# Order of the sample batches' key transposes in the memory attention of both layers

## The chip, the cores and the metric

One core of a Trainium2 chip runs one launch of the program. The metric is the device time of that launch in microseconds (us), the median of several executions. The engines are named as in the profile: PE (TensorE, matrix products and transposes), DVE (VectorE), ACT (ScalarE), POOL (GpSimd) and SP (SyncE); the last two mainly issue transfers here.

## What is computed

One step of a hybrid decoder with two layers (a state-space layer, then a dilated sliding-window attention layer), for one prompt of 512 tokens and for eight sample batches of 4 tokens each, side by side. In each layer the mixer is followed by an attention over a memory and by a SwiGLU. The part around the change is the memory attention, four heads of width 256 over 256 memory rows:

```python
def mem_attn(h, mk, mv, w_q, q_g, w_o):
    bt, L, _ = h.shape
    q = rms_norm((h @ w_q).reshape(bt, L, MEM_HEADS, MEM_HEAD_DIM), q_g)
    s = jnp.einsum('blhd,bmhd->bhlm', q, mk.astype(q.dtype)).astype(jnp.float32) * MEM_HEAD_DIM ** -0.5
    p = jax.nn.softmax(s, axis=-1)
    o = jnp.einsum('bhlm,bmhd->blhd', p.astype(mv.dtype), mv)
    return o.astype(h.dtype).reshape(bt, L, MEM_HEADS * MEM_HEAD_DIM) @ w_o
```

The prompt's keys and values are made from a memory input in the same launch. Each of the eight sample batches has its own cached keys and values, 1 MB of each per batch and layer, which come from the chip's memory.

## The kernel before

Each engine runs one instruction list, written out by hand in the order in which it is to work; semaphores tie the lists together. Whatever PE writes goes to PSUM, which has eight banks. A planner (`item`, L115) deals the banks out in turn, in the order in which PE fills them; `fill` (L170) makes PE wait until the bank's last content has been read out, which the reader signals through `free` (L184). So a piece of PE work waits for whoever reads the piece eight banks before it.

The memory attention is planned in `plan_memattn` (L285) and runs in `pe_memattn` (L2021), `a_memattn` (L2156) and `v_memattn` (L2231), once in each layer. After the query projections and norms (up to L2247) it runs one loop over heads h = 0 to 4, in which pieces of three heads overlap. On PE a turn of the loop has these pieces:

- the prompt's scores of head h, first half (four products of two row tiles, L2056, one bank),
- for h of 1 and more the turned weights of head h-1: eight transposes of the softmax weights (L2106, two banks),
- the scores of head h, second half (L2056, one bank),
- the outputs of head h-1 (L2124, two banks).

Between these pieces stand the sample batches' keys. A batch b is sixteen transposes of its cached keys (L2077, four tiles of one bank each) and behind them the sample scores of batch b-1 (sixteen products with 32 columns, L2067, one bank). The table `KEYS` says, for each head, which batches stand behind the first half of the scores, which behind the second half and which behind the outputs. All three engines and the planner read the same table. At the end come the samples' softmax, the cached values (L2089) and the output projection (L1763), which runs through a split of its weights into two parts (L1966 on ACT, L1972 on DVE).

On the other engines: DVE takes the maximum of a half of the scores (L2282), scales it (L647), copies tiles 0 and 2 of a batch out of PSUM (L2299), reads the sample scores of the batch before (L2289, L2292), normalises a head's weights (L2278), copies half of the turned weights (L2263) and takes the low part of the outputs (L2269). ACT does the exps of a half of the scores (L2190), which free that half's bank, copies tiles 1 and 3 of a batch (L2202), the other half of the turned weights (L2180) and the high part of the outputs (L2185). Ahead of the first maximum DVE still has to finish the norms of head 3 (L663, L2247) and to clear and fill the samples' queries (L2257, L2259).

The cached keys and values come in through five slots (`NCK`). POOL issues their sixteen loads in each layer in order (`sp_cache`, L1997, the issue at L2019): the load that reuses a slot waits until the batch that was in it has been transposed, and the last three loads wait until the first three values have been used.

Of the kernel before, what the change touches and what calls it, by code (L numbers as in the profile page):

```python
# [43 lines left out]
def hybrid_step(nc, a, o):  # L44

    with ExitStack() as ctx:
# [68 lines left out]
        def item(*key):  # L115

            while turn_of[0] % 8 in held:
                turn_of[0] += 1
            bank = turn_of[0] % 8
            turn_of[0] += 1  # L120
            items[key] = newest[0] = bank + 8 * uses[bank]
            uses[bank] += 1
# [154 lines left out]
        def plan_keys(l, b):  # L277
            for i in range(4):
                item("skT", l, b, i)
            if b >= 1:  # L280
                item("ssT", l, b - 1)

        KEYS = (((0,), (1, 2), ()), ((3,), (4,), (5,)), ((6,), (7,), ()), ((), (), ()))

        def plan_memattn(l):  # L285
            for h in range(MH):
# [11 lines left out]
            for h in range(MH + 1):  # L298
                if h < MH:
                    item("ms", l, h, 0)  # L300
                    for nb in KEYS[h][0]:
                        plan_keys(l, nb)
# [3 lines left out]
                if h < MH:  # L306
                    item("ms", l, h, 1)
                    for nb in KEYS[h][1]:
                        plan_keys(l, nb)
# [5 lines left out]
                if h < MH:  # L315
                    for nb in KEYS[h][2]:
                        plan_keys(l, nb)
# [1703 lines left out]
        def pe_memattn(pe, l):  # L2021
# [29 lines left out]
            def scores(h, q):  # L2051
                pe.wait_ge(S("qn_ready"), MH * l + h + 1)
                b = fill(pe, ("ms", l, h, q))
                for c in range(2):
                    for d in range(2):
                        ins = t.matmul(b[:, 256 * c:256 * c + 256], qT[:, 2 * h + d, tsl(2 * q + c)],  # L2056
                                       mKT[:, l, 2 * h + d, :], start=(d == 0), stop=(d == 1))
                filled(("ms", l, h, q), ins)
# [12 lines left out]
            def sample_keys(nb):  # L2071
                ck_ready(pe, l, nb)
                for i in range(4):
                    b = fill(pe, ("skT", l, nb, i))
                    for q in range(4):
                        f, c = 2 * i + q // 2, q % 2
                        ins = t.transpose(b[:, P * q:P * q + P], ck[:, nb % NCK, c, P * f:P * f + P], ident[:])  # L2077
                    filled(("skT", l, nb, i), ins)
                if nb >= 1:
                    sample_scores(nb - 1)  # L2080
# [14 lines left out]
            for h in range(MH + 1):  # L2095
                if h < MH:
                    scores(h, 0)
                    for nb in KEYS[h][0]:
                        sample_keys(nb)
# [8 lines left out]
                if h < MH:  # L2108
                    scores(h, 1)
                    for nb in KEYS[h][1]:  # L2110
                        sample_keys(nb)
# [15 lines left out]
                if h < MH:  # L2127
                    for nb in KEYS[h][2]:
                        sample_keys(nb)
# [1268 lines left out]
```

## Time and profile before

| | us |
|---|---|
| median of three executions | 2027.8 (2027.68 to 2029.68) |
| the profiled execution | 2028.73 |
| its span in the profile | 2026.8 |
| PE busy in it | 1864.1 (92%) |
| DVE busy | 1047.6 (52%) |
| ACT busy | 738.3 (36%) |

The times of the rows are those of the one profiled execution, counted from the start of its span. The memory attention's loop over heads lies at 372 to 458 us in layer 0 and at 1478 to 1564 us in layer 1. A timeline row has the start, the length, the engine, the line of the kernel, the operation with its output and input, the number of instructions merged into the row and, in square brackets, how long the engine was idle before it and on whom it waited. The granted clock (PEclk) is a share of TensorE's full speed.

### The profile page before, as it was taken

How to read it: one execution, taken by the hardware profiler on the slowest of the kernel's cores; microseconds unless marked ns; L12 is line 12 of the kernel's file. 1: busy time of each engine (PE TensorE's matmuls, PEld its weight loads, DVE VectorE, ACT ScalarE, POOL GpSimd, SP SyncE). 2: the span in 40 equal slices, each digit the busy share in tenths (PEclk: the TensorE clock that was granted, in tenths of full speed). 3: DMA queues.
4: the chain of work that ended last, by engine and by line, in shares of the span. 5: the costliest groups of instructions: out<-in, count | busy, mean ns of one | idle time of the engine just before them, and what ended most of it. 6: DMA issues, size and time to landing. Idle time of an engine off the chain costs nothing.

```text
span 2026.8 us, 35552 instructions
## 1 busy us (share of the span) xinstructions
PE 1864.1 (92%) x15078; PEld 1723.9 (85%) x15078; DVE 1047.6 (52%) x1724; ACT 738.3 (36%) x1193; POOL 165.2 (8%) x212
## 2 busy tenths in 40 slices
PE   6786999879999999999999988877997999999998
PEld 5676999749999999999998976725974999999998
DVE  6999565654434345237887148512564443344422
ACT  5244464332433333125444247401432343333311
POOL 2353000000000000002000100410000000000000
PEclk8998999999999999999999999978988999999999
DMA  7363355441422332221223322894143233223221
GB/s 184 108 104 62 115 167 187 146 146 43 125 83 83 85 110 65 86 71 52 74 73 112 104 80 74 258 236 145 63 156 115 72 103 97 83 83 98 86 86 45
DMA packets 222001, 216.07 MB, mean 107 GB/s; under 512 B 21612, under 2 KB 205240, under 8 KB 219832
## 3 DMA queue, kind: packets, MB, share of 16 engines
q1 hardware_dynamic: 203768, 140.65, 24.3%
q0 software_dynamic: 17120, 70.13, 10.9%
q10 hardware_dynamic: 992, 3.54, 0.5%
q8 instruction: 93, 1.52, 0.3%
q14 instruction: 28, 0.23, 0.0%
HBM read 198.26 MB, written 11.83 MB: 104 GB/s over the span
## 4 chain that ended last, share of the span: by engine, by line
PE 62%; DVE 8%; DMA 4%; ACT 2%; issue 1%; POOL 0%; DVEq 0%; ACTq 0%; SPq 0%; POOLq 0%
PE ps L1763 50%; PE ps L2573 3%; DVE arena L663 2%; PE ps L1493 1%; DMA arena<-in_cache_swa_v_dram 1%; DMA arena<-in_cache_mem_v_dram 1%; DVE arena L2815 1%; DMA ring<-in_cache_swa_v_dram 1%; PE ps L2912 1%; ACT arena L2845 1%; PE ps L2977 1%; DVE ring_r L2492 1%; PE ps L2562 1%; PE ps L2077 1%; PE ps L2514 1%
## 5 line engine op out<-in xcount | busy, mean ns | idle before, releaser
L1763 PE MATMUL ps<-h_ffn_r,w_parts_r 128*128 128x272 f32 x3328 | 557.3, 288 | 1.5 <-DVE w_parts_r L1756 1.5
L1763 PEld LDWEIGHTS ps<-h_ffn_r,w_parts_r 128*128 128x128 f32 x3328 | 469.9, 189 | 2.0 <-DVE w_parts_r L1756 1.9
L1763 PE MATMUL ps<-h_lo_r,w_parts_r 128*128 128x272 f32 x1920 | 379.9, 288 | 0.9 <-DVE act_lo_r L1855 0.9
L1763 PEld LDWEIGHTS ps<-h_lo_r,w_parts_r 128*128 128x128 f32 x1920 | 295.0, 188 | 1.4 <-DVE act_lo_r L1855 1.4
L1750 ACT ACTIVATE w_parts_r<-ring 128x2048 fp32r<-128x2048 f32 (+1 forms) x76 | 128.5, 1691 | 343.0 <-PE ps L1763 343.0
L1871 DVE TENSOR_TENSOR arena<-ps,rstd 128x272 f32<-128x272 f32 (+1 forms) x176 | 69.2, 436 | 286.4 <-PE ps L1763 286.4
L1756 DVE TENSOR_TENSOR w_parts_r<-ring,w_parts_r 128x2048 fp32r<-128x2048 f32 (+1 forms) x76 | 152.9, 2011 | 119.6 <-ACT w_parts_r L1750 118.9
L1763 PE MATMUL ps<-act_lo_r,w_parts_r 128*128 128x272 f32 x704 | 145.2, 288 | 0.0
L641 DVE TENSOR_TENSOR arena<-arena 128x32 f32<-128x32 f32 (+7 forms) x216 | 128.4, 607 | 21.9 <-ACT arena L2172 14.8
L1763 PE MATMUL ps<-h_hi_r,ring_r 128*128 128x272 f32 x640 | 135.1, 293 | 0.0
L663 DVE RECIPROCAL arena<-arena 128x544 f32<-128x544 f32 (+3 forms) x42 | 115.6, 2753 | 12.3 <-ACT arena L2162 7.6
L1763 PEld LDWEIGHTS ps<-act_lo_r,w_parts_r 128*128 128x128 f32 x704 | 110.5, 188 | 0.0
L1763 PEld LDWEIGHTS ps<-h_hi_r,ring_r 128*128 128x128 f32 x640 | 103.5, 194 | 0.0
L1828 ACT ACTIVATE arena<-arena 128x272 f32<-128x272 f32 x88 | 34.3, 432 | 160.2 <-DVE arena L1871 160.2
L1763 PE MATMUL ps<-h_hi_r,wq_hi_r 128*128 128x272 f32 x256 | 57.2, 306 | 14.3 <-DVE h_lo_r L1522 11.7
L1387 PE MATMUL ps<-ring,hT 128*128 128x256 f32 x256 | 61.1, 400 | 8.6 <-DMA ring<-in_mem_w_kv_dram 5.5
L1387 PEld LDWEIGHTS ps<-ring,hT 128*128 128x128 f32 x256 | 51.1, 202 | 17.0 <-issue 9.6
L1763 PE MATMUL ps<-x_hi_r,wo_hi_r 128*128 128x272 f32 x256 | 55.4, 299 | 7.7 <-DVE h_hi_r L2338 7.7
L1542 ACT ACTIVATE arena<-xT 128x544 f32<-128x544 f32 x40 | 26.0, 653 | 98.9 <-DVE xT L1503 82.1
L1763 PEld LDWEIGHTS ps<-h_hi_r,wq_hi_r 128*128 128x128 f32 x256 | 42.3, 196 | 16.3 <-issue 11.2
L1898 DVE TENSOR_TENSOR xT<-xT,ps 128x272 f32<-128x272 f32 x32 | 12.6, 434 | 82.5 <-PE ps L1763 82.5
L1763 PE MATMUL ps<-h_lo_r,wq_hi_r 128*128 128x272 f32 x256 | 54.9, 297 | 0.0
(434 smaller groups left out, 3528.5 us busy)
## 6 DMA issues: line engine op xcount, KB each, us to landing
ring<-in_ffn_w_in_dram SPq DMA_DIRECT2D x88, 512.0 KB, 5.0
ring<-in_ffn_w_out_dram SPq DMA_DIRECT2D x16, 1408.0 KB, 6.3
ring<-in_attn_w_qkv_dram SPq DMA_DIRECT2D x18, 1024.0 KB, 5.0
arena<-in_cache_mem_k_dram POOLq DMA_DIRECT2D x16, 1024.0 KB, 8.8
arena<-in_cache_mem_v_dram POOLq DMA_DIRECT2D x16, 1024.0 KB, 5.4
ring<-in_mem_w_kv_dram SPq DMA_DIRECT2D x12, 1024.0 KB, 5.8
ring<-in_mem_w_q_dram SPq DMA_DIRECT2D x8, 1024.0 KB, 5.9
ring<-in_mem_w_o_dram SPq DMA_DIRECT2D x8, 1024.0 KB, 5.1
```

The lines of the kernel that those rows point to most:

```text
L641: L.did(v.tensor_tensor(out, x, y, op), sem)
L663: L.did(v.reciprocal(out, x), sem)
L1387: ins = t.matmul(b[:, 256 * c:256 * c + 256], memT[:, k, P * c:P * c + P], w[:, k, :], start=(k == 0), stop=(k == KT - 1))
L1493: last = [nc.tensor.matmul(b[h][:, 0:HT], w[:, k, P * m:P * m + P], src[:, k, half(h)], start=(k == 0), stop=(k == kt - 1)) for h in range(2)]
L1542: L.did(nc.scalar.activation(squares(k, m), xT[:, m], ACT.Square), "sq_ready")
L1750: nc.scalar.activation(w_part(q, 0, key), w_raw(l, key), ACT.Copy).then_inc(S(f"w_hi{q % 2}"), 1)
L1756: nc.vector.tensor_tensor(w_part(q, 1, key), w_raw(l, key), w_part(q, 0, key).bitcast(F32), ALU.subtract) \
L1763: last = [t.matmul(outs[h], wp[:, k, cs], x[:, half(h)], start=start and n == 0, stop=stop and n == 2) for h in range(2)]
L1828: nc.scalar.activation(sgf[:, u, half(h)], sgf[:, u, half(h)], ACT.Silu).then_inc(S("gated"), 1)
L1871: nc.vector.tensor_tensor(sgf[:, u, h] if j < 2 else act[:, k, h], ps[:, m % 8, 0:HT], rstd[:, h], ALU.mult).then_inc(S(f"bank_free{m % 8} ...
L2077: ins = t.transpose(b[:, P * q:P * q + P], ck[:, nb % NCK, c, P * f:P * f + P], ident[:])
L2573: last = [t.matmul(b[i][:, 256 * c:256 * c + 256], x[:, k, tsl(2 * i + c)], y[:, k, :], start=(k == 0 and m == 0), stop=(k == KT - 1 and m ...
```

## The change

The table `KEYS` is written anew. It has four entries, one for each head; each holds the batches behind the first half of the scores, behind the second half and behind the outputs of the head before.

```diff
-        KEYS = (((0,), (1, 2), ()), ((3,), (4,), (5,)), ((6,), (7,), ()), ((), (), ()))
+        KEYS = (((0, 1), (2,), ()), ((3, 4), (5,), ()), ((6, 7), (), ()), ((), (), ()))
```

So batch 1 stands ahead of the second half of head 0's scores instead of behind it; batch 4 ahead of the turned weights of head 0 instead of behind the second half of head 1's scores; batch 5 ahead of the outputs of head 0 instead of behind them; batch 7 ahead of the turned weights of head 1 instead of behind the second half of head 2's scores. Batches 0, 2, 3 and 6 keep their places. Planner, PE, ACT and DVE all follow the table, in both layers. The state-space stage is not touched.

## Rows read from the trace of the kernel before

**Rows 1.** The page, section 4: the chain's shares of the span by engine.
```profile
PE 62%; DVE 8%; DMA 4%; ACT 2%; issue 1%; POOL 0%; DVEq 0%; ACTq 0%; SPq 0%; POOLq 0%
```

**Rows 2.** Timeline of PE, layer 0, the start of the loop over heads.
```profile
372.46 1.89 PE L2056 MATMUL ps<-mKT,arena 128*128 128x256 f32 x8
...
377.66 1.04 PE L2077 MATMUL ps<-ident,arena 128*128 128x128 f32 x8
383.33 1.97 PE L2077 MATMUL ps<-ident,arena 128*128 128x128 f32 x8 [4.63 <-ACT arena L2190]
385.23 1.94 PE L2067 MATMUL ps<-arena 128*32 128x256 f32 x16
387.10 2.58 PE L2077 MATMUL ps<-ident,arena 128*128 128x128 f32 x16
...
390.60 1.99 PE L2056 MATMUL ps<-mKT,arena 128*128 128x256 f32 x8
```

**Rows 3.** Timeline of DVE, layer 0.
```profile
381.34 0.68 DVE L2282 TENSOR_REDUCE arena<-ps 128x2 f32<-128x512 f32 x1
...
392.64 0.69 DVE L2282 TENSOR_REDUCE arena<-ps 128x2 f32<-128x512 f32 x1 [1.47 <-PE ps L2056]
...
393.85 1.14 DVE L2278 TENSOR_SCALAR arena<-arena 128x256 f32<-128x256 f32 x4
394.90 1.28 DVE L2299 COPY arena<-ps 128x512 f32<-128x512 f32 x2
...
421.70 0.69 DVE L2269 TENSOR_TENSOR h_hi_r<-ps,x_hi_r 128x512 fp32r<-128x512 f32 x1 [1.02 <-ACT x_hi_r L2185]
```

**Rows 4.** Timeline of ACT, layer 0.
```profile
382.26 0.47 ACT L2190 ACTIVATE arena<-ps,arena 128x256 f32<-128x256 f32 x1 [6.54 <-DVE arena L647]
...
421.07 0.60 ACT L2185 ACTIVATE x_hi_r<-ps 128x512 fp32r<-128x512 f32 x1 [1.12 <-PE ps L2124]
```

**Rows 5.** Timeline of PE, layer 0, the later part of the stage.
```profile
395.28 1.09 PE L2106 MATMUL ps<-ident,arena 128*128 128x128 f32 x8
...
420.96 1.07 PE L2067 MATMUL ps<-arena 128*32 128x256 f32 x16
...
428.62 1.31 PE L2106 MATMUL ps<-ident,arena 128*128 128x128 f32 x8 [4.66 <-DVE arena L2278]
...
457.71 0.82 PE L1763 MATMUL ps<-x_hi_r,wo_hi_r 128*128 128x272 f32 x2 [3.85 <-DVE h_hi_r L2338]
```

**Rows 6.** Timeline of PE, layer 1: the same two idle stretches.
```profile
1488.73 1.97 PE L2077 MATMUL ps<-ident,arena 128*128 128x128 f32 x8 [3.27 <-ACT arena L2190]
...
1534.27 1.97 PE L2106 MATMUL ps<-ident,arena 128*128 128x128 f32 x8 [4.66 <-DVE arena L2278]
```

**Rows 7.** Chain that ended last, layer 1: start us, us, what.
```profile
1496.33 1.93 PE ps L2056 x8
...
1502.02 1.73 PE ps L2056 x8
1503.75 1.75 PE ps L2077 x16
1505.50 1.00 PE ps L2067 x16
```

**Rows 8.** Busy time by stretches, layer 0: stretch, length, five engines, PEclk, DMA, GB/s.
```profile
383.30:388.40 5.10, 5.07 (x30) 3.47 (x31) 2.65 (x7) 2.95 (x8) 0.72 (x1) 0.50 0.27 61
388.40:391.00 2.60, 2.60 (x30) 1.82 (x29) 1.49 (x3) 1.19 (x2) 0.72 (x1) 1.00 0.71 290
...
429.00:437.00 8.00, 8.00 (x33) 5.02 (x35) 1.94 (x5) 3.51 (x7) 0.00 (x0) 0.79 0.00 0
```

**Rows 9.** Timeline of POOL, layer 0: the last three loads of cached values.
```profile
438.11 2.44 POOL L2019 DMA_DIRECT2D arena<-in_cache_mem_v_dram  x3 [20.69 <-PE ps L2089]
```

**Rows 10.** Busy time by stretches, layer 1.
```profile
1528.00:1536.00 8.00, 3.34 (x16) 2.81 (x15) 5.93 (x15) 1.62 (x6) 0.00 (x0) 0.74 0.01 3
1536.00:1545.00 9.00, 9.00 (x60) 5.31 (x62) 3.24 (x5) 4.39 (x8) 0.72 (x1) 0.85 0.00 1
```

## The prediction

> **What bounds the kernel now.** I read the page's chain first: 62% of what ended last is TensorE (PE) work [rows 1]. An edit of order can therefore gain only where PE stands still, and loses where it leaves PE less to do ahead of a stop that comes anyway. So I next read PE's timeline over the memory attention of layer 0 (369 to 458 us) and asked where the idle stretches are and what ends them.
>
> The first is the one that the edit touches. PE runs the first half of head 0's scores (372.46), the key transposes of batch 0, the second half of the scores and, from 377.66, the first eight transposes of batch 1, up to 378.70 us; then it waits 4.63 us for ScalarE (ACT) L2190 [rows 2]. L2190 is the exp of the first half of the scores, and it frees a PSUM bank: one bank for scores, four for batch 0, one for scores, two for batch 1 make eight, so the third tile of batch 1 needs the first half's own. That exp starts at 382.26, right behind VectorE's (DVE's) maximum of 381.34, and DVE has the norms of head 3 and the clearing of a buffer ahead of that, none of which depends on the order edited here [rows 3, 4]. The second stretch, 4.66 us before 428.62, waits for the softmax weights of head 2 (DVE L2278); 3.85 us before the projection at 457.71 wait for DVE L2338 [rows 5]. Between 383.33 and 422 us PE has no gap: the weights of head 0, say, are ready at 393.85 + 1.14 = 394.99, before PE turns them at 395.28 [rows 3, 5]. Layer 1 repeats the pattern, with 3.27 us of waiting at 1488.73 and 4.66 us at 1534.27 [rows 6].
>
> **The change part by part.** It moves four batches in PE's, ACT's and DVE's order together: batch 1 ahead of the second half of head 0's scores, batch 4 ahead of the turned weights of head 0, batch 5 ahead of the outputs of head 0, batch 7 ahead of the turned weights of head 1. Nothing is added or removed, and PSUM banks still go round in turn.
>
> *Batch 1.* PE will meet scores (one bank), batch 0 (four) and three tiles of batch 1 (three), and stop at the fourth tile, which needs the first scores' bank. The release is the same exp, so PE restarts at the same 383.33. Ahead of the stop it no longer does the second half of the scores, and does one tile more. After the restart it therefore owes eight score products more and four transposes fewer. Eight score products last 1.73 us at full clock behind transposes and 1.93 behind the sample products; sixteen transposes last 1.75, so four last 0.44 [rows 7]. Net 1.73 - 0.44 = **1.29 us** per layer. With the dearer neighbour it would be 1.93 - 0.44 = 1.49, as the moved scores now follow sample products; I take 1.29, because the first scores of head 2 lose that same neighbour (they follow outputs instead of batch 5). PE's idle stretch grows by as much, from 4.63 to about 5.9 us in layer 0 and from 3.27 to 4.6 in layer 1.
>
> The granted clock is 0.50 (1.2 GHz) from 383.3 to 388.4, then 1.00 (2.4 GHz) [rows 8]. Restart and gapless work are the same after the change, so I leave the rise where it is: part of the moved scores is run at half speed, and as much of what followed is run at full speed instead. The sum stays 1.29.
>
> In that slow stretch PE ran only transposes and 32-column sample products, and the clock rose nonetheless [rows 2, 8]. The Trainium skill (TensorE: Matmul & The Clock Gate, Part 4) says that transposes don't count as busy in the same way for the clock gate. By that rule the score products, which will stand in the stretch, would bring the rise sooner (a rival, below); these rows speak against it.
>
> *What DVE and ACT owe for batch 1.* A wait moves: on DVE the copy of batch 0's sample scores will stand ahead of the maximum of the second half. DVE waits there for PE with that maximum, the copies of batch 2 and all else queued behind it. Who needs them: the second half's bank is wanted by the second tile of batch 3, which PE reaches 1.75 (batch 2) + 1.00 (sample products) + 1.73 (scores) + 0.44 = 4.9 us after those scores end; the maximum 0.69, two exps of 0.47 and some 0.5 between them are 2.1 us [rows 3, 4, 7]. Covered by 2.8 us.
>
> *Batches 4, 5 and 7.* Ahead of the turned weights PE will have one batch more, 1.75 + 1.00 us of cover for the weights; but PE doesn't wait there now, so there is nothing to gain. The cost to fear is banks. The tightest is the fourth tile of batch 4, which takes the bank of batch 3's first tile: PE gets there 1.75 + 1.00 + 3 x 0.44 = 4.07 us after the scores of head 1 end (390.60 + 1.99 = 392.59), while DVE, from the same point, does maximum, four L2278 and the first copy behind them, which ends half of 1.28 after 394.90, thus 2.95 us after 392.59 [rows 2, 3, 7]. Slack 1.1 us; were it gone, PE would wait for what is missing. Batch 7 has the same place one head later. I cost the three moves at nothing, bounds -0.2 (a group of products with a cheaper neighbour, 1.93 - 1.73) and +0.5 us per layer (half the slack missed).
>
> *Queues.* POOL issues the cache loads in order, each behind the read of the batch five places before it, so a load that leaves 1 us later or 2.5 us sooner is still five batches ahead of its use, and worth nothing. The last three loads leave together at 438.11, when the first values have been used [rows 9]; they move with PE, and so does SP's weight load behind DVE's split.
>
> *Does the delay reach the end?* The second idle stretch could swallow it if DVE's chain there started from something fixed. It doesn't: the outputs of head 1 are followed on PE by sample products at 420.96; ACT's copy of those outputs starts at 421.07 after a wait for PE (L2124), DVE's subtraction at 421.70 after a wait for that copy, and behind it on DVE stand the sample maximum, a memset and the weights that PE awaits at 428.62 [rows 3 to 5]. So the delay is passed on whole, and through the last values' loads to the projection.
>
> *Sum.* 2 x 1.29 = 2.6 us, bounds 2 x (1.29 - 0.2) = 2.2 and 2 x (1.49 + 0.5) = 4.0. The profiled execution took 2028.73 us (2026.8 of span and 1.9 around it), so 2031.3 against itself; it lies 0.9 above the median of 2027.8, and against the median the forecast is **2030.4 us**, 0.13% slower. About 0.2% (4.1 us) is what a measurement of this kernel can tell from no change.
>
> **The rivals.**
> *The clock rises too late (slower).* Place: the restart behind the longer first idle stretch. If the rise comes one slow stretch of the seen length (5.1 us at 0.50) later in one of the two layers, half of it, 2.55 us, is lost on top: 2.6 + 2.55 = 5.2, **2033.0 us**. It decides where the clock hasn't risen before the first scores of head 1. For it: the idle stretch grows by a quarter and more, and at the second idle stretch the lower clock lies differently in the two layers although the work is the same (0.79 over 429 to 437; 0.74 and 0.85 over 1528 to 1545), so its moments aren't tied to the work alone [rows 8, 10]. Against: after the restart PE works without a gap as before.
> *The delay is absorbed.* If DVE's chain in the second idle stretch had slack to PE, the stage would end where it does: **2027.8 us**. Against it: DVE's and ACT's rows there each begin after a wait that PE's outputs end [rows 3, 4].
> *The second slow stretch misses the work.* In layer 0 the clock behind 428.62 was low for 8 x 0.21 / 0.5 = 3.4 us, 1.7 lost; in layer 1 for 9 x 0.15 / 0.5 = 2.7 us behind 1536 and the 1.7 from 1534.27 to there, 2.2 lost [rows 5, 6, 8, 10]. Shifted by 1.3 us the work could miss it: up to 3.9 us gained, 2.6 - 3.9 = -1.3, **2026.5 us**. Both layers would have to be lucky.
> *The scores bring the clock up at once.* With score products in the slow stretch the rise could come up to 5.1 us sooner, 2.55 us back in each layer: 2.6 - 5.1 = -2.5, **2025.3 us** [rows 8]. The rule of the clock gate page named above points this way. Against it: the rise at 388.4 came without any such product [rows 2].
>
> **How the numbers follow.** Forecast 0.66, late clock 0.15, absorbed 0.11, second stretch missed 0.05, scores raise the clock 0.03. The range takes in the bounds 2.2 to 4.0, the absorbed case and the late clock: 2027.5 to 2033.1 leaves out the last two and the worse part of the first rival. Slower by over 0.2% (above 2031.9): the late clock and a tail of 0.06 of the forecast, 0.21. Faster by over 0.2% (under 2023.7): beyond every case, 0.03. Within: 0.76.
>
> **What would show it.** In the changed trace PE's first idle stretch in layer 0 should begin near 377.4 and end near 383.3 on ACT L2190, with four transposes behind it; the scores of head 1 should start 8.5 to 8.7 us after that restart (now 390.60 - 383.33 = 7.3); no gap on PE up to head 1's outputs; the wait for L2278 still 4.7 us; the stage, first scores to projection (457.71 - 372.46 = 85.3 us), about 1.3 longer. The prediction is wrong if PE waits before batch 4's fourth tile or before the outputs, if the granted clock stays at 0.50 for over 6 us of work after the restart, or if the stage doesn't grow.

## The result and the profile after

The changed kernel takes 2032.2 us against 2028.0 us, medians of 20 executions each: ratio 1.0021, 95% interval 1.0014 to 1.0029, which is 4.2 us more (2.8 to 5.9). The forecast was 2030.4 us, 2.6 us more, in a range of 2027.5 to 2033.1. Executions of one and the same kernel spread over some 6 to 10 us here, so a median says little below 1.5 us; the stretches of the profile say more, and the reading goes by them.

The profiled execution took 2034.16 us, with a span of 2032.2. Timeline of PE in the changed kernel, layer 0, the start of the loop over heads (columns as in [rows 2]):

```profile
374.66 3.05 PE L2056 MATMUL ps<-mKT,arena 128*128 128x256 f32 x8
377.55 3.22 PE L2077 MATMUL ps<-ident,arena 128*128 128x128 f32 x28
385.58 1.12 PE L2077 MATMUL ps<-ident,arena 128*128 128x128 f32 x4 [4.81 <-ACT arena L2190]
386.86 1.94 PE L2067 MATMUL ps<-arena 128*32 128x256 f32 x16 [0.17 <-issue]
388.73 2.93 PE L2056 MATMUL ps<-mKT,arena 128*128 128x256 f32 x8
391.50 1.91 PE L2077 MATMUL ps<-ident,arena 128*128 128x128 f32 x16
393.33 1.07 PE L2067 MATMUL ps<-arena 128*32 128x256 f32 x16
394.34 1.99 PE L2056 MATMUL ps<-mKT,arena 128*128 128x256 f32 x8
```

Ahead of the stop stand now 28 transposes (batch 0 and three tiles of batch 1) where there were scores and 24 transposes [rows 2]; the stop is ended by the same L2190, 10.92 us after the first scores against 10.87; behind it come four transposes, then the sample products, then the moved scores. In layer 0 the stop is 4.81 us and in layer 1 5.92, where the prediction had 5.9 and 4.6: which layer has the shorter stop depends on where the first scores run at the lower clock (3.05 us instead of 1.89 in layer 0 here; before the change it was layer 1) and PE so stops later; the restart doesn't move with it. The same timeline, layer 1:

```profile
1492.75 1.11 PE L2077 MATMUL ps<-ident,arena 128*128 128x128 f32 x4 [5.92 <-ACT arena L2190]
1494.03 1.93 PE L2067 MATMUL ps<-arena 128*32 128x256 f32 x16 [0.17 <-issue]
1495.90 2.31 PE L2056 MATMUL ps<-mKT,arena 128*128 128x256 f32 x8
...
1500.89 1.99 PE L2056 MATMUL ps<-mKT,arena 128*128 128x256 f32 x8
...
1538.80 1.97 PE L2106 MATMUL ps<-ident,arena 128*128 128x128 f32 x8 [4.66 <-DVE arena L2278]
```

The second idle stretch is 4.66 us long as before [rows 5, 6]: nothing was swallowed there.

Four marks on PE's timeline cut the stage in each layer: the first scores, the restart behind the first stop, the first scores of head 1, the turned weights of head 2 behind the second stop, and the first product of the projection. A table of the starts' differences, in us, layer 0 / layer 1, for this kernel and those of the experiments:

| kernel | scores to restart | to head 1's scores | to turned weights of head 2 | to projection | stage |
|---|---|---|---|---|---|
| before | 10.87 / 10.92 | 7.27 / 7.53 | 38.02 / 38.01 | 29.09 / 29.88 | 85.25 / 86.34 |
| after | 10.92 / 10.87 | 8.76 / 8.14 | 37.91 / 37.91 | 28.74 / 30.43 | 86.33 / 87.35 |
| e1, batch 1 only | 10.87 / 10.92 | 8.61 / 8.63 | 38.01 / 38.01 | 30.32 / 30.61 | 87.81 / 88.17 |
| e2, batches 4, 5, 7 only | 10.87 / 10.87 | 7.28 / 7.75 | 37.91 / 37.91 | 29.42 / 29.99 | 85.48 / 86.52 |
| e3, scores first | 10.92 / 10.92 | 9.00 / 7.46 | 38.01 / 38.01 | 30.17 / 29.42 | 88.10 / 85.81 |
| e4, queries cleared late | 8.29 / 8.29 | 9.11 / 9.58 | 38.01 / 38.00 | 29.84 / 30.43 | 85.25 / 86.30 |
| e5, doubled ahead | 10.86 / 10.87 | 6.81 / 6.78 | 38.01 / 38.01 | 29.47 / 29.95 | 85.15 / 85.61 |
| e6, doubled behind | 10.91 / 10.91 | 6.80 / 6.67 | 39.73 / 39.73 | 28.24 / 30.55 | 85.68 / 87.86 |
| e7, weights cleared late | 10.86 / 10.91 | 7.20 / 6.75 | 36.44 / 36.45 | 27.38 / 30.57 | 81.88 / 84.68 |
| e8, both clearings moved | 8.28 / 8.28 | 6.60 / 5.18 | 36.45 / 36.45 | 27.26 / 29.47 | 78.59 / 79.38 |
| e9, the change over e8 | 8.28 / 8.29 | 8.38 / 8.59 | 36.36 / 36.37 | 29.15 / 29.38 | 82.17 / 82.63 |
| e10, batches 4, 5, 7 over e8 | 8.28 / 8.28 | 6.52 / 6.80 | 36.36 / 36.36 | 27.26 / 29.64 | 78.42 / 81.08 |
| e11, the change again | 10.92 / 10.91 | 8.75 / 8.92 | 37.92 / 37.92 | 29.19 / 29.70 | 86.78 / 87.45 |

The first and third columns repeat to 0.06 us wherever nothing in them was edited. The second and fourth vary by up to 2.4 us, in the main with the granted clock. For the second column that can be taken out: with a mean granted clock c over a length of t, (1 - c) x t of it is time lost to the lower clock. That is exact only while PE works; a wait at the lower clock counts half. Busy time by stretches, from the restart to head 1's scores, the kernel before and then the one after:

```profile
383.33:390.60 7.27, 7.27 (x56) 4.92 (x56) 3.85 (x8) 4.11 (x10) 1.34 (x2) 0.65 0.44 146
1488.73:1496.26 7.53, 7.53 (x57) 5.18 (x57) 3.85 (x8) 4.11 (x10) 1.34 (x2) 0.63 0.40 139
```

```profile
385.58:394.34 8.76, 8.60 (x61) 5.76 (x61) 3.75 (x8) 3.61 (x10) 1.35 (x2) 0.71 0.36 122
1492.75:1500.89 8.14, 7.97 (x61) 5.32 (x61) 3.75 (x8) 3.61 (x10) 1.35 (x2) 0.76 0.39 129
```

Before: 7.27 x 0.65 = 4.73 and 7.53 x 0.63 = 4.74 us. After: 8.76 x 0.71 = 6.22 and 8.14 x 0.76 = 6.19. At full clock the edit costs 1.49 and 1.45 us there, **1.47 us** per layer, and the third column gives 0.10 back: 1.37 per layer, 2.7 us in all. The clock itself took 2.5 and 2.8 us before, 2.5 and 1.9 after.

### The profile page after: what moved, and what is told of

It is laid out like the page before. It is cut to its first block, busy times and chain, and to the rows that moved or that the text cites. A ratio compares the mean times of both kernels' runs of the same rounds, so it can differ in the third digit from the quotient of the medians.

```text
span 2032.2 us, 35552 instructions
## 1 busy us (share of the span) xinstructions
PE 1870.1 (92%) x15078; PEld 1727.7 (85%) x15078; DVE 1047.9 (52%) x1724; ACT 737.6 (36%) x1193; POOL 165.5 (8%) x212
## 4 chain that ended last, share of the span: by engine, by line
PE 62%; DVE 8%; DMA 4%; ACT 2%; issue 1%; POOL 0%; DVEq 0%; ACTq 0%; SPq 0%; POOLq 0%
PE ps L1763 50%; PE ps L2573 3%; DVE arena L663 2%; PE ps L1493 1%; DMA arena<-in_cache_swa_v_dram 1%; DMA arena<-in_cache_mem_v_dram 1%; DVE arena L2815 1%; PE ps L2912 1%; DMA ring<-in_cache_swa_v_dram 1%; ACT arena L2845 1%; DVE ring_r L2492 1%; PE ps L2977 1%; PE ps L2562 1%; PE ps L2056 1%; PE ps L2077 1%
## 5 line engine op out<-in xcount | busy, mean ns | idle before, releaser
L1387 PE MATMUL ps<-ring,hT 128*128 128x256 f32 x256 | 67.4, 429 | 9.7 <-DMA ring<-in_mem_w_kv_dram 6.1
L1387 PEld LDWEIGHTS ps<-ring,hT 128*128 128x128 f32 x256 | 55.4, 219 | 19.9 <-issue 10.2
L1763 PE MATMUL ps<-h_hi_r,wo_hi_r 128*128 128x272 f32 x256 | 54.7, 296 | 0.0
```

Of the source, the lines that this page charges most:

```text
L1387: ins = t.matmul(b[:, 256 * c:256 * c + 256], memT[:, k, P * c:P * c + P], w[:, k, :], start=(k == 0), stop=(k == KT - 1))
L1763: last = [t.matmul(outs[h], wp[:, k, cs], x[:, half(h)], start=start and n == 0, stop=stop and n == 2) for h in range(2)]
```

## The experiments

Each ratio is to executions of the kernel before made beside the run's own, with its 95% interval. 0.1% is 2.0 us.

**e1: batch 1 alone.**

```diff
-        KEYS = (((0,), (1, 2), ()), ((3,), (4,), (5,)), ((6,), (7,), ()), ((), (), ()))
+        KEYS = (((0, 1), (2,), ()), ((3,), (4,), (5,)), ((6,), (7,), ()), ((), (), ()))
```

> Only batch 1 is moved ahead of the second half of head 0's scores; batches 4, 5 and 7 stay where they were. Theory A (work that left the time before PE's stop is all of the cost): the stage from first scores to projection grows by 1.0 to 1.3 us in each layer, as with the whole change (85.25 to 86.33 us in layer 0, 86.34 to 87.35 in layer 1), and the median rises by 2.0 to 2.6 us over the kernel before. Theory B (batches 4, 5 and 7 carry part of the 4.2 us measured): the stage grows by less than 0.7 us per layer and the median by under 1.5 us.

Ratio 1.0026 (1.0013 to 1.0038). The stretch from the restart to head 1's scores is as long as with the whole change (8.61 and 8.63 us); the others are those of before, but for the last, which is at the long end of its spread in both layers. The stage grew by 2.6 and 1.8 us and the time by 5.3 us (2.6 to 7.7), both more than expected; the part that stands in the edited stretch, 1.3 and 1.1 us, lies where Theory A has it.

**e2: batches 4, 5 and 7 alone.**

```diff
+        KEYS = (((0,), (1, 2), ()), ((3, 4), (5,), ()), ((6, 7), (), ()), ((), (), ()))
```

> Batches 4, 5 and 7 are moved, batch 1 stays behind the second half of the scores. Theory A: the stage keeps its length to 0.3 us (85.25 us in layer 0, 86.34 in layer 1) and the median is that of before to 0.5 us. Theory B: the stage grows by 0.4 us or more per layer, the median by 1.5 us or more.

Ratio 1.0014 (1.0000 to 1.0027), 2.8 us more: by the time alone that is Theory B's side, with an interval that reaches down to nothing, and e1 and e2 together would make 8.1 us, twice what the whole change takes. The profile speaks for Theory A: restart and head 1's scores as before, to 0.22 us, and the stretch in which these batches stand is 0.10 us shorter in both layers. Stage +0.23 and +0.18. So the 2.8 us don't stand in the stage that was edited; in the profile these moves cost nothing, and e10, below, has the same by its time.

**e3: both halves of the scores ahead of batch 0.**

```diff
+        KEYS = (((), (0, 1, 2), ()), ((3,), (4,), (5,)), ((6,), (7,), ()), ((), (), ()))
```

> Batch 0 is moved behind the second half of head 0's scores too, so that both halves stand ahead of all transposes; all else as before. Eight banks still hold two halves, batch 0 and two tiles of batch 1 ahead of PE's stop, so PE does the same work before it. Theory A (only the side of the stop counts): stage and median as before, 0 to 0.3 us off. Rival (the order of pieces as such costs, by neighbours or by DVE's order): the stage changes by 0.5 us or more in either direction.

Ratio 1.0009 (0.9997 to 1.0021). The restart is where it was, but what follows isn't: 9.00 us in layer 0, 7.46 in layer 1. Timeline of PE, layer 0:

```profile
384.96 0.66 PE L2077 MATMUL ps<-ident,arena 128*128 128x128 f32 x4 [3.57 <-ACT arena L2190]
385.87 0.66 PE L2077 MATMUL ps<-ident,arena 128*128 128x128 f32 x4 [0.26 <-ACT arena L2190]
387.15 1.93 PE L2067 MATMUL ps<-arena 128*32 128x256 f32 x16 [0.63 <-ACT arena L2202]
```

On ACT the exps of both halves now stand ahead of its copies of batch 0, and the sample products wait for the second of these copies (L2202): 2.19 us from restart to sample products in both layers, where before they began 1.90 us behind the restart [rows 2]. Without the clock's part the stretch is 9.00 x 0.62 = 5.6 and 7.46 x 0.77 = 5.7 us, 0.9 above before, and 0.5 to 0.6 above the old order where PE restarts at full clock as it does here (e5, 6.81 x 0.75 = 5.1); the rest of the difference between the layers is the clock's. So not only the side of the stop counts: what ACT has to do between the release and the copies does too. The expectation was wrong in that.

**e4: the samples' queries cleared behind the first maximum.** On DVE the memset and the copy ahead of the first maximum move behind the copies of batch 0 (`queries()` holds the memset and the copy).

```diff
             scaled(MH - 1)
-            L.settle()
-            L.did(v.memset(qz, 0.0))
...
                 for nb in KEYS[h][0]:
                     sample_keys(nb)
+                if h == 0:
+                    queries()
```

> The order of before; on DVE the clearing of the samples' queries (1.76 us) and the copy behind it (0.29 us) stand behind the first maximum and the copies of batch 0 instead of ahead of them. Theory A (PE's stop ends when DVE's chain has reached the first maximum and ACT the first exp): the stop ends 2.0 us sooner, and the sample products then wait for the queries at most 0.5 us; the stage shrinks by 1.3 to 2.0 us per layer, the median by 2.6 to 4.0 us. Rival (the stop ends for another reason, or the clearing only moves the wait to the sample products): the stage shrinks by less than 0.5 us.

Ratio 0.9998 (0.9985 to 1.0011): no gain. Timeline of PE, layer 0:

```profile
380.92 1.13 PE L2077 MATMUL ps<-ident,arena 128*128 128x128 f32 x8 [2.05 <-ACT arena L2190]
383.84 1.93 PE L2067 MATMUL ps<-arena 128*32 128x256 f32 x16 [1.79 <-DVE arena L2261]
```

The stop ends 2.6 us sooner, as its cause demands, but the sample products then wait 1.79 us for the cleared queries (L2261 here is the copy L2259; not 0.5: the copies of batch 0, 1.28 us, stand ahead of the clearing on DVE). The two stretches together are 0.7 and 0.6 us shorter than before, and the last stretch, 0.8 and 0.6 us longer, takes that back. The rival's second half holds: the wait only moved.

**e5 and e6: eight score products done twice, ahead of the stop or behind it.** The second time they write the same bank anew, so only PE's time changes.

```diff
+                for rep in range(2 if (h, q) == (0, 1) else 1):
+                    for c in range(2):
+                        for d in range(2):
+                            ins = t.matmul(b[:, 256 * c:256 * c + 256], qT[:, 2 * h + d, tsl(2 * q + c)],
+                                           mKT[:, l, 2 * h + d, :], start=(d == 0), stop=(d == 1))
```

(e6 has `(1, 0)` in place of `(0, 1)`.)

> The order of before; PE makes the eight products of the second half of head 0's scores twice into the same bank, the second time over the first, so that the output is the same: 1.73 us more PE work ahead of the stop. Theory A (work ahead of the stop is free): PE's idle stretch shrinks by 1.7 us, from 4.63 to about 2.9 in layer 0; the restart lies 10.9 us after the first scores and the scores of head 1 7.3 to 7.7 us after the restart, as before. Rival (PE work costs its time wherever it stands): the restart or the scores of head 1 come 1.7 us later.

> The order of before; PE makes the eight products of the first half of head 1's scores twice, the first piece of scores behind the restart. Theory A (work behind the stop is paid in full): the time from the restart to the turned weights of head 2, 45.3 to 45.5 us before, grows by 1.7 us in each layer, and the wait for L2278 ahead of them stays 4.7 us. Rival (the second idle stretch swallows it): the wait for L2278 shrinks to about 2.9 us and the time from the restart to the turned weights stays.

One execution each. In e5 the stop shrinks to 2.90 us in both layers, the restart stays, and nothing behind it grows: 1.73 us of PE work for nothing. The 6.81 and 6.78 us behind the restart are even less than the 7.3 to 7.7 expected: PE restarts at full clock there, and the lower clock takes 1.7 us instead of 2.5 and 2.8. In e6 the third stretch grows from 38.01 to 39.73, by exactly 1.72 us, in both layers, and the second stop stays. Timeline of PE in e6, layer 0 (the kernel's lines stand one later here):

```profile
391.96 3.72 PE L2057 MATMUL ps<-mKT,arena 128*128 128x256 f32 x16
...
431.69 1.97 PE L2107 MATMUL ps<-ident,arena 128*128 128x128 f32 x8 [4.66 <-DVE arena L2279]
```

The expected sum from the restart to the turned weights grew by 1.2 and 0.9 us only, since the part ahead of the doubled products was 6.80 and 6.67 us in this execution, shorter than before; the edit stands behind that part.

**e7: the samples' weights cleared late.** On DVE the memset behind the samples' maximum moves behind the turned weights of head 2.

```diff
                     turned_weights(h - 1)
+                if h == MH - 1:
+                    L.did(v.memset(pz, 0.0))
                 largest(h, 1)
...
                     L.ts(st[:, 8:9], st[:, 10:11], -SC, None, ALU.mult, sem="snmx_ready")
-                    L.did(v.memset(pz, 0.0))
```

> The order of before; on DVE the clearing of the samples' weights (1.76 us, line 2330) moves from ahead of the maximum of head 3's first half to behind the turned weights of head 2, where DVE idles 3.2 us. Theory A (the second idle stretch is DVE's chain alone): the wait for L2278 in the second idle stretch falls from 4.66 to about 2.9 us, the stage is 1.2 to 1.8 us shorter in each layer and the median 2.4 to 3.6 us lower. Rival (something else ends last there): the wait is over 4 us still, and the median within 1 us of before.

Ratio 0.9989 (0.9979 to 1.0000), 2.2 us less, just short of the 2.4 to 3.6 expected; the stage is 3.4 and 1.7 us shorter. The second stop falls from 4.66 to 3.10 us, not to the expected 2.9, and the third stretch by 1.57 us in both layers, of the 1.76 us that the memset takes. The stop still ends on DVE's L2278: it is DVE's chain that PE waits for there.

**e8: both clearings moved.** As e7, and POOL clears the queries when PE has done the norms of head 3, ahead of its next cache load; DVE only waits for that, behind its first maximum.

```diff
+                if n == NCK:
+                    m = items[("mn", l, MH - 1, 1)]
+                    sp.wait_ge(S(f"bank_full{m % 8}"), m // 8 + 1)
+                    nc.gpsimd.memset(qz, 0.0).then_inc(S("qz_zero"), 1)
...
                 largest(h, 0)
+                if h == 0:
+                    L.need("qz_zero", l + 1)
+                    L.did(v.tensor_copy(own(qz), qT[:, :, SEQ:].rearrange("p f (b t) -> p f b t", b=DB)), "qz_ready")
```

> As the run before, and the clearing of the samples' queries is done by POOL when the norms of head 3 have left PE, so that DVE has only the first maximum, then the 0.29 us copy, ahead of its copies for batch 0. Theory A: PE's first stop ends 2.0 us sooner (8.9 us or less after the first scores instead of 10.9), the sample products don't wait for the queries, and the stage is 2.5 to 3.8 us shorter than before in each layer; median 5 to 7.5 us lower. Rival (POOL's clearing is late, or the gain falls to the lower clock): the stage gains no more than the run before.

Ratio 0.9946 (0.9932 to 0.9959), 11 us less than before, more than expected. POOL's memset takes 1.80 us, 371.62 to 373.42, and is done long before DVE wants it. The restart comes 8.28 us behind the first scores, the sample products 1.28 us behind the restart. The stage is 6.7 and 7.0 us shorter: 2.6 in the first stretch, 1.6 in the third, the rest where the clock acts. In layer 1 the clock stayed at full from the restart to head 1's scores. Timeline of PE in layer 1 (PE's and ACT's lines stand four later in e8 to e10: L2081 is L2077, L2071 is L2067, L2194 is L2190), and then busy time by stretches for both layers (the clock is the third number from the end):

```profile
1477.86 1.09 PE L2081 MATMUL ps<-ident,arena 128*128 128x128 f32 x8 [2.04 <-ACT arena L2194]
1479.14 1.07 PE L2071 MATMUL ps<-arena 128*32 128x256 f32 x16 [0.19 <-issue]
```

```profile
379.67:386.27 6.60, 6.45 (x56) 4.25 (x57) 4.04 (x8) 4.11 (x10) 1.34 (x2) 0.74 0.52 176
1477.86:1483.04 5.18, 4.99 (x56) 3.50 (x56) 4.05 (x8) 4.11 (x10) 1.34 (x2) 1.00 0.58 186
```

**e9 and e10: the changed table over e8, whole and without batch 1.**

```diff
-        KEYS = (((0,), (1, 2), ()), ((3,), (4,), (5,)), ((6,), (7,), ()), ((), (), ()))
+        KEYS = (((0, 1), (2,), ()), ((3, 4), (5,), ()), ((6, 7), (), ()), ((), (), ()))
```

(e10: `((0,), (1, 2), ())` as the first entry.)

> The whole change laid over the kernel with both clearings moved, in which PE's first stop lasts 2.0 us instead of 4.6. Theory A (the moved scores leave the time ahead of the stop and are paid behind it, whatever the stop's length): the restart stays 8.3 us after the first scores, the time from there to head 1's scores grows by 1.1 to 1.4 us per layer against the same kernel with the old order, the time from head 1's scores to head 2's turned weights shrinks by 0.1; the median is 2.4 to 4 us above that kernel. Rival (the longer idle stretch costs through the clock): with the stop near 3.3 us and the clock lower more often, the growth is 2 us or more per layer and the median 5 us or more above.

> Only batches 4, 5 and 7 moved, over the kernel with both clearings moved. Theory A: restart and head 1's scores as in that kernel, the time from head 1's scores to head 2's turned weights 0.1 us shorter in each layer; median equal to 1 us. Rival (these moves cost through banks or ACT): 0.3 us or more longer.

e10: ratio 0.9941 (0.9924 to 0.9958) to the kernel before, as e8, and the third stretch 0.09 us shorter. e9: ratio 0.9968 (0.9954 to 0.9982): over this kernel the change costs some 5 us (medians of 2021.2 against 2016.5 in e10), near the size that the rival had. From restart to head 1's scores it takes 8.38 and 8.59 us against 6.52 and 6.80 in e10, 1.8 us more in each layer, above Theory A's 1.1 to 1.4. Busy time by stretches for e9 and for e10, and then PE's timeline in e9, layer 0:

```profile
381.01:389.39 8.38, 7.75 (x61) 5.19 (x61) 3.96 (x8) 3.62 (x10) 1.35 (x2) 0.80 0.42 136
1482.53:1491.12 8.59, 7.96 (x60) 5.52 (x60) 3.95 (x8) 3.60 (x10) 1.34 (x2) 0.80 0.42 154
```

```profile
381.89:388.41 6.52, 6.52 (x56) 4.19 (x56) 4.05 (x8) 4.11 (x10) 1.34 (x2) 0.74 0.51 178
1479.96:1486.76 6.80, 6.61 (x56) 4.72 (x56) 4.05 (x8) 4.11 (x10) 1.34 (x2) 0.75 0.56 198
```

```profile
381.01 0.66 PE L2081 MATMUL ps<-ident,arena 128*128 128x128 f32 x4 [3.34 <-ACT arena L2194]
382.30 1.93 PE L2071 MATMUL ps<-arena 128*32 128x256 f32 x16 [0.63 <-ACT arena L2206]
```

But the clock isn't why: it took 8.38 x 0.20 = 1.7 and 8.59 x 0.20 = 1.7 us in e9, 6.52 x 0.26 = 1.7 and 6.80 x 0.25 = 1.7 in e10. The 1.8 us are the moved scores (1.93 behind sample products) less 0.15 for batch 2's transposes, which now follow scores (1.75) instead of sample products (1.90), with nothing off for the four transposes spared, because ACT's copies hold the sample products back to 1.29 us behind the restart anyway (1.31 and 1.28 in e10): where PE restarts at full clock the four transposes are soon done and it waits 0.63 us for ACT (L2206 here is the copy L2202). Against e8, whose layer 1 lost nothing to the clock, the difference there is larger by that. So Theory A had the cause with too small a size, and the rival nearly the size without the cause.

**e11: the change again.** No edit.

> The whole change once more, for two further samples of each stretch. Theory A: first scores to restart 10.9 us, restart to head 1's scores 8.1 to 8.8, from there to head 2's turned weights 37.9, the median 2 to 4 us over before. Rival (part of the cost lies outside the memory attention): the stretches outside it, 372 to 375, 1018 to 1023 and 462.5 to 463.1 us in the profiles so far, lie above these.

Ratio 1.0020 (1.0009 to 1.0032). The stretches repeat, but for 8.92 us in layer 1, a little over what was expected. At full clock the second one is 8.75 x 0.71 = 6.2 and 8.92 x 0.70 = 6.2 us, as in the first profile of the change:

```profile
384.69:393.44 8.75, 8.58 (x60) 5.73 (x60) 3.75 (x8) 3.60 (x10) 1.34 (x2) 0.71 0.36 122
1493.69:1502.61 8.92, 8.75 (x60) 5.86 (x60) 3.75 (x8) 3.60 (x10) 1.34 (x2) 0.70 0.35 118
```

Outside the stage this profile has 373.8, 1022.2 and 462.1 us: inside the spread of the kernels that share that code (371.4 to 374.7, 1017.7 to 1022.9, 462.0 to 463.1).

## Why the prediction was right

**The mechanism held.** The same exp ends the first stop at the same distance from the first scores; work ahead of it is free (e5) and work behind it is paid in full (e6); the scores moved from one side to the other, and in the profiles batch 1 alone carries the cost (e1 against e2; their times don't separate the two). The time lay in the range and the direction was as forecast. The size was met less well: 4.2 us is more than the sum's own upper bound of 4.0, and the forecast of 2.6 lies just under the interval (2.8 to 5.9). The range reaches beyond 4.0 because of the late clock, which didn't come; that the time lies inside it is in part luck. The measured ratio, 1.0021, lies just beyond the 0.2% that was taken as the bound of no change, so on the three chances the outcome sits on the line between the likeliest and the one that had 0.21.

**Batch 1's term was mis-sized.** The prediction took 1.73 - 0.44 = 1.29 us and put 1.93 - 0.44 = 1.49 as the upper bound, with the argument that head 2's first scores would give the 0.20 back. Measured at full clock it is 1.47 us, and the give-back shows as 0.10 us in the third stretch (e2, e10): 1.37 per layer. That 1.47 lies so near 1.49 is chance, for it is made up otherwise. The moved scores do take 1.93. But batch 2's transposes, which the prediction left as they were, now follow scores instead of sample products. Chain that ended last, the changed kernel, layer 1 (scores behind sample products, transposes behind scores, transposes behind sample products):

```profile
1500.95 1.93 PE ps L2056 x8
1502.88 1.75 PE ps L2077 x16
...
1505.63 1.90 PE ps L2077 x16
```

That is 0.15 less. And the four transposes spared are worth 0.31, not 0.44: the sample products began 1.90 us behind the restart before and 1.28 us after, both at half speed, and half of 0.62 is 0.31. Thus 1.93 - 0.15 - 0.31 = 1.47. The 0.31 comes from a hold that the prediction didn't see (it had no gap on PE up to head 1's outputs): the sample products don't start until 1.28 us behind the restart, because ACT copies batch 0 only behind the exps that release PE. Before, eight transposes at the lower clock covered that; four at the lower clock leave 0.17 us of waiting, four at full clock 0.63. The row of the 0.17 names no engine; that it is ACT's copy is taken from e9, whose row names it and where the products start at the same distance. Sparing transposes there saves less than their time.

**Batches 4, 5 and 7.** Cost nothing, as forecast, and gain 0.1 us per layer; PE doesn't wait before batch 4's fourth tile or before the outputs.

**The second stop passes everything on.** Its wait is 4.66 us after the change, in e6 with 1.72 us added ahead of it, and, to 0.01 us, in every other kernel that leaves the memset behind the samples' maximum in its place. The rival that the delay is absorbed is out, and e7 shows the other way round that DVE's chain there is what PE waits for.

**The clock.** The rival of a late rise didn't come about: behind the restart the lower clock took 2.5 and 1.9 us after the change (2.5 and 2.7 in e11), 2.5 and 2.8 before. Nor did the scores bring the clock up at once: in layer 0 the moved scores took 2.93 us where full clock takes 1.9, so they themselves ran partly at the lower clock. The second slow stretch wasn't missed either: from the turned weights of head 2 to the projection the sum of both layers is 58.97 us before and 59.17 after.

**What stays open.** The stage in the two profiles grew by 1.08 + 1.01 = 2.1 us, by the full-clock terms 2.7, and the timed difference is 4.2 us with 2.8 as the lower end of its interval (e11: 4.1, from 1.8). The stretches outside the stage differ between profiles by 3 us and more whether the order was changed or not, and the last stretch of the stage by 2; a part of the 4.2 us may be that, or a share of lower clock that a few profiles don't show. e2's 2.8 us, which don't stand in its stage either, are of that kind. The runs don't settle it.

## What to carry to other kernels

When an engine stops for a resource whose release doesn't depend on its own work, order the pieces so that the most work, not the most pieces, fits ahead of the stop: here each piece took a PSUM bank, and 1.7 us of scores took one bank as did 0.44 us of transposes. Then ask what sets the release: taking 1.8 us of clearing out of DVE's chain ahead of each of two stops was worth 11 us, more than twice the 4.2 that the order cost. And look at what else the releasing engine owes next, since the first piece behind the stop may wait for that.

## What the runs showed of the hardware

Behind the first stop, TensorE's lower clock took 1.7 to 3.4 us of the stretch of 6 to 9 us up to head 1's scores wherever it was read here, and once nothing: e8's two layers stop 2.04 us at the same place for the same reason, both restart at full clock (eight transposes in 1.13 and 1.09 us), and only in layer 0 do the sample products behind them run at half speed (1.94 us against 1.07; mean clock 0.74 against 1.00). In e8 the shorter stops so paid more than their own length: the stage is 6.7 and 7.0 us shorter, 4.2 of it in the two stretches that end with a stop. The clock rose again while PE ran nothing but transposes and 32-column products (e8, e10, and [rows 2, 8] before the change).
